# Start of a decoder trunk on eight cores: order and queues of the first loads, and two units computed row by row

**Profiler page.** The page is one execution under the profiler, slowest core; times in us unless marked ns, Lnnn a source line. Parts: engine busy times, 40 slices in busy tenths (PEclk is TensorE's granted clock), DMA queues, the critical chain, the costliest instruction groups (busy, mean ns, idle before and its releaser), DMA issues.

```text
span 828.5 us, 14763 instructions; the slowest of 8 cores (826.2 to 828.5 us)
## 1 busy us (share of the span) xinstructions
PE 797.4 (96%) x4768; PEld 788.3 (95%) x4768; DVE 535.9 (65%) x968; ACT 294.1 (36%) x602; POOL 136.2 (16%) x192
## 2 busy tenths in 40 slices
PE   3899999999999999999999999999999999999994
PEld 2799999999999999999999999999999999999994
DVE  2357778687762477752786868788776236777346
ACT  2632336533330033335542336642343003333332
POOL 1022001701001100006300100450000000000342
PEclk9899999999999999999999999999999999999998
DMA  8559565735434544459549865662542454443605
GB/s 254 175 163 286 137 168 189 235 111 159 150 107 147 184 153 159 136 197 287 184 136 305 255 173 152 205 186 68 155 137 76 135 165 145 133 153 91 189 22 208
DMA packets 33434, 138.06 MB, mean 167 GB/s; under 512 B 3904, under 2 KB 14592, under 8 KB 24000
## 3 DMA queue, kind: packets, MB, share of 16 engines
q0 software_dynamic: 17344, 100.21, 39.1%
q1 hardware_dynamic: 15728, 36.12, 14.4%
q10 hardware_dynamic: 288, 0.79, 0.2%
HBM read 118.88 MB, written 10.03 MB: 156 GB/s over the span
## 4 chain that ended last, share of the span: by engine, by line
PE 86%; DMA 5%; DVE 4%; issue 2%; ACT 1%; DVEq 0%; SPq 0%; POOL 0%; ACTq 0%; POOLq 0%
PE ps L388 40%; PE ps L409 23%; PE ps L414 11%; PE ps L460 6%; PE ps L476 6%; DMA wsl<-w 3%; DMA cbuf<-yfT 2%; DVE X L811 2%; PE ps L373 1%; DVE tmp L926 1%; DVE X L943 1%; PE ps L489 0%; PE ps L485 0%; DVE yfT L881 0%; DVE yfT L936 0%
## 5 line engine op out<-in xcount | busy, mean ns | idle before, releaser
L388 PE MATMUL ps<-hT,wsl 128*128 128x384 f32 (+1 forms) x1152 | 199.8, 332 | 7.2 <-DVE hT L804 6.1
L388 PEld LDWEIGHTS ps<-hT,wsl 128*128 128x128 f32 x1152 | 193.7, 192 | 10.7 <-issue 10.5
L388 PE MATMUL ps<-yfT,wsl 128*128 128x384 f32 (+1 forms) x1176 | 193.5, 324 | 0.6 <-DMA wsl<-w 0.6
L388 PEld LDWEIGHTS ps<-yfT,wsl 128*128 128x128 f32 x1176 | 191.2, 188 | 0.8 <-issue 0.8
L1005 DVE TENSOR_TENSOR X<-X,ps 128x384 f32<-128x384 f32 (+1 forms) x96 | 50.4, 531 | 98.7 <-PE ps L388 72.0
L1211 POOL DMA_DIRECT2D wsl<-w x70 | 37.8, 541 | 464.2 <-PE ps L388 312.7
L414 PE MATMUL ps<-hT,wsl 128*128 128x256 f32 (+1 forms) x608 | 107.2, 308 | 0.0
L414 PEld LDWEIGHTS ps<-hT,wsl 128*128 128x128 f32 x608 | 97.0, 188 | 0.0
L1171 DVE TENSOR_TENSOR wsum<-wsl 128x512 fp32r<-128x512 f32 x76 | 52.2, 687 | 31.6 <-PE ps L409 31.6
L671 ACT ACTIVATE tmp<-ps 128x384 f32<-128x384 f32 x66 | 32.4, 491 | 113.1 <-PE ps L409 108.8
L589 ACT ACTIVATE sq<-X 128x384 fp32r<-128x384 f32 (+1 forms) x96 | 47.0, 504 | 68.3 <-DVE X L1005 42.5
(11 more groups left out here) (93 smaller groups left out, 976.4 us busy)
## 6 DMA issues: line engine op xcount, KB each, us to landing
wsl<-w POOLq DMA_DIRECT2D x70, 1024.0 KB, 6.0
wsl<-wd POOLq DMA_DIRECT2D x28, 704.0 KB, 5.0
xin<-xT SPq DMA_DIRECT2D x10, 768.0 KB, 17.1
X<-xT SPq DMA_DIRECT2D x10, 768.0 KB, 8.3
yT<-X SPq DMA_DIRECT2D x10, 384.0 KB, 2.4
yT<-X SPq DMA_DIRECT2D x4, 768.0 KB, 11.3
hT<-wd POOLq DMA_DIRECT2D x4, 704.0 KB, 11.2
cbuf<-yfT SPq DMA_DIRECT2D x16, 144.0 KB, 15.0
```

Of the source, the lines that this page charges most:

```text
L388: mm = e.matmul(ps[:, k, 0:n1 - n0], weights[:, (kc * mw + m) * 128:(kc * mw + m + 1) * 128], src(bi, kc), start=(kc == 0), stop=(kc == kc ...
```

**Starting point.**

| what | value |
|---|---|
| time of the profiled execution | 830.0 us |
| its span in the profile, slowest core | 828.5 us |
| spans of the 8 cores | 826.2 to 828.5 us |
| granted TensorE clock, mean of the cores | 0.990 to 0.994 |
| TensorE busy | 797.4 us, 96% |
| first squares start (x of block 0 has landed) | 9.14 us |
| x of block 0 (1024 KB), from issue to landing | 7.6 us |

**Reference program.**

```python
h = rmsnorm(x, g_mix)
z = h @ w_in                                # 1024 -> 5*512
b_gate, c_gate, v, glu_val, glu_gate = split(z, 5)
y_a = b_gate * causal_dwconv(c_gate * v, conv_a_w)        # width 3
u_b = glu_val * sigmoid(glu_gate)                         # the first units of the kernel
y_b = silu(layernorm(causal_dwconv(u_b, conv_b_w) + bias))  # width 31
x = x + concat(y_a, y_b) @ w_out
h2 = rmsnorm(x, g_ffn)
x = x + (silu(h2 @ w_gate) * (h2 @ w_up)) @ w_down
y = rmsnorm(x, g_final)
```

**Modification.** Block 0's x is loaded in two halves, the first by the SyncE queue and the second by the ScalarE queue; the parameters follow the first half. GpSimd issues slab 0, slab 1 once both halves have landed, and slabs 2 and 3 once the second half of block 1's x has landed. VectorE also squares rows 5, 6 and 7 of block 1. The units (0,0) and (0,1), the first ones of blocks 0 and 1, take each normalised row into both banks before the next row; the two banks then finish together.

```diff
--- before.py
+++ after.py
@@ -27,7 +27,7 @@
 NB = 3
 NT = 4
 NSQ = 9
-FIRST_ON_VECTOR = (2, 5, 7)
+ON_VECTOR = {(0, 2), (0, 5), (0, 7), (1, 5), (1, 6), (1, 7)}
 NU4 = 3
 NF = 7
 
@@ -277,6 +277,7 @@
 
         bank_of = {}
         sq_of = {}
+        slot_before, before_slot = {}, {}
 
 
         tmp_of, tmp_before, held = {}, {}, {}
@@ -310,7 +311,7 @@
 
         def x_load(g, bi, dc):
 
-            return 2 * bi + (dc // 4 if (g, bi) != (0, 0) else 0)
+            return 2 * bi + dc // 4
 
         def end_slab(dc):
             return hT[:, 1408 * (dc - NSLOT):1408 * (dc - NSLOT + 1)]
@@ -495,6 +496,19 @@
                 unit(slab_glu(g, j), 0, 8, hs, g, "val", (g, j), bi, "val_free", h1)
                 unit(slab_glu(g, j), 1, 8, hs, g, "gate", (g, j), bi, "sig", h1, free=(bi == NB - 1))
 
+            def glu_by_rows(j, bi):
+
+                n0, n1 = GROUPS[0][3][bi]
+                n = slab_glu(0, j)
+                w.wait_ge(*after("slab_in", n))
+                banks = [bank(("val", 0, j, bi), ("val_free", 0, j, bi)), bank(("gate", 0, j, bi), ("sig", 0, j, bi))]
+                for kc in range(8):
+                    w.wait_ge(*after("h", 0, "n1", bi, kc))
+                    for m, k in enumerate(banks):
+                        mm = e.matmul(ps[:, k, 0:n1 - n0], wsl[:, n % NSLOT, (2 * kc + m) * 128:(2 * kc + m + 1) * 128],
+                                      row(hT, 0, bi, kc), start=(kc == 0), stop=(kc == 7))
+                mm.then_inc(sem["mm_glu"], hit("mm_glu", ("val", 0, j, bi), ("gate", 0, j, bi)))
+
             stat(0, "n1", 0)
             for g in range(NG):
                 last_g = g == NG - 1
@@ -503,7 +517,10 @@
                 hs = lambda bi, kc: row(hT, g, bi, kc)
                 ys = lambda bi, kc: yfT[:, kc, GROUPS[g][3][bi][0]:GROUPS[g][3][bi][1]]
                 for i, (j, bi) in enumerate(glu_units(g)):
-                    glu(g, j, bi)
+                    if g == 0 and i in (0, 2):
+                        glu_by_rows(j, bi)
+                    else:
+                        glu(g, j, bi)
                     if i < 2 and g:
                         for b in range(NB):
                             stat(g - 1, "fin", b, 7 * i, 6 + i)
@@ -684,16 +701,21 @@
                 e.activation(buffer(use, n1 - n0), ps[:, bank_of["fg", g, hf, c, SINGLE[g]], 0:n1 - n0], AF.Silu).then_inc(
                     sem["silu_done"], hit("silu_done", use))
 
+            n = GROUPS[0][3][0][1]
+            e.dma_start(out=row(xin, 0, 0, 4, 4), in_=x_d[:, BLOCK_AT[0, 0] + 4 * n:BLOCK_AT[0, 0] + 8 * n]).then_inc(
+                sem["x_in0_1"], hit("x_in0_1", ("x_in", 0, 1), by=16))
             table("natural_log_exp_and_others")
-            for dc in range(8):
-                if dc in FIRST_ON_VECTOR:
-                    square_slot((0, "n1", dc, 0), ("stat", 0, "n1", dc, 0))
-                else:
-                    square(0, "n1", dc, 0)
-            root(0, "n1", 0, bcr)
-            for dc in range(8):
-                square(0, "n1", dc, 1)
-            root(0, "n1", 1, bcr)
+            before_slot.clear()
+            for bi in range(2):
+                for dc in range(8):
+                    if (bi, dc) in ON_VECTOR:
+                        s = square_slot((0, "n1", dc, bi), ("stat", 0, "n1", dc, bi))
+                        slot_before[dc, bi] = before_slot.get(s)
+                    else:
+                        square(0, "n1", dc, bi)
+                        s = sq_of[0, "n1", dc, bi]
+                    before_slot[s] = ("stat", 0, "n1", dc, bi)
+                root(0, "n1", bi, bcr)
             for g in range(NG):
                 last_g = g == NG - 1
                 table("sigmoid_and_others")
@@ -787,11 +809,15 @@
         def dve_program(e, after):
             w = Waits(e)
 
-            def first_square(dc):
-                n0, n1 = GROUPS[0][3][0]
-                w.wait_ge(*after("x_in", 0, x_load(0, 0, dc)))
-                e.tensor_tensor(sq[:, sq_of[0, "n1", dc, 0], 0:n1 - n0], row(xin, 0, 0, dc), row(xin, 0, 0, dc), ALU.mult).then_inc(
-                    sem["sqv_done"], hit("sqv_done", ("sq", 0, "n1", dc, 0)))
+            def first_squares(bi):
+                n0, n1 = GROUPS[0][3][bi]
+                for of, dc in sorted(ON_VECTOR):
+                    if of == bi:
+                        w.wait_ge(*after("x_in", 0, x_load(0, bi, dc)))
+                        if slot_before[dc, bi] is not None:
+                            w.wait_ge(*after(*slot_before[dc, bi]))
+                        e.tensor_tensor(sq[:, sq_of[0, "n1", dc, bi], 0:n1 - n0], row(xin, 0, bi, dc), row(xin, 0, bi, dc), ALU.mult).then_inc(
+                            sem["sqv_done"], hit("sqv_done", ("sq", 0, "n1", dc, bi)))
 
             def apply_h(g, which, bi, dc):
                 n0, n1 = GROUPS[g][3][bi]
@@ -1011,10 +1037,10 @@
             e.memset(epsb[:, :], EPS).then_inc(sem["init_done"], hit("init_done", ("eps",)))
             e.memset(uhl[:, :, :, :].bitcast(F32), 0.0).then_inc(sem["init_done"], hit("init_done", ("u0",)))
             e.memset(cvh[:, :, :], 0.0).then_inc(sem["init_done"], hit("init_done", ("cv0",)))
-            for dc in FIRST_ON_VECTOR:
-                first_square(dc)
+            first_squares(0)
             for dc in range(8):
                 apply_h(0, "n1", 0, dc)
+            first_squares(1)
             for dc in range(8):
                 apply_h(0, "n1", 1, dc)
             for g in range(NG):
@@ -1256,6 +1282,11 @@
             summed = {}
 
             for n in range(NSLOT):
+                if n == 1:
+                    for i in range(2):
+                        w.wait_ge(*after("x_in", 0, i))
+                if n == 2:
+                    w.wait_ge(*after("x_in", 0, 3))
                 load_slab(n)
             for g in range(NG):
                 for j in range(4):
@@ -1313,10 +1344,11 @@
                     for h in range(2):
                         i = 2 * bi + h
                         name = "x_in%d_%d" % (g, i)
-                        d0, rows = (4 * h, 4) if (g, bi) != (0, 0) else (0, 8)
                         if (g, i) != (0, 1):
-                            e.dma_start(out=row(xin, g, bi, d0, rows), in_=x_d[:, at + d0 * n:at + (d0 + rows) * n]).then_inc(
+                            e.dma_start(out=row(xin, g, bi, 4 * h, 4), in_=x_d[:, at + 4 * h * n:at + 4 * (h + 1) * n]).then_inc(
                                 sem[name], hit(name, ("x_in", g, i), by=16))
+                    if (g, bi) == (0, 0):
+                        e.dma_start(out=par[:, :], in_=par_d[:, :]).then_inc(sem["par_in"], hit("par_in", ("par_in",), by=16))
 
             def load_residual(g):
 
@@ -1365,7 +1397,6 @@
                     e.dma_start(out=cbT[32 * q:32 * q + 32, j, 0:P * W].bitcast(F32),
                                 in_=cvo[:, j % 2, q, 0:W].bitcast(F32)).then_inc(sem[name], hit(name, *ends, by=16))
 
-            e.dma_start(out=par[:, :], in_=par_d[:, :]).then_inc(sem["par_in"], hit("par_in", ("par_in",), by=16))
             load_x(0)
             e.dma_start(out=mask[:, :], in_=mask_d[:, :]).then_inc(sem["mask_in"], hit("mask_in", ("mask_in",), by=16))
             e.dma_start(out=wc[:, :, :, :], in_=wc_d.rearrange("r (i m p) -> r i m p", i=16, m=NM)).then_inc(sem["wc_in"], hit("wc_in", ("wc_in",), by=16))
```

**Estimate beforehand.** With TensorE busy 96% of the span, only the start could move, and transfers bound it. Loads 3.5 plus row-by-row 1.5 make 5 us, less about 0.5 in waits: 829.6 - 4.5 = 825.1 us, range 821.5 to 828.8.

**After the run.** Run time stayed within half a per cent, down by 0.3%.

The changed kernel took 828.09 us (median of 25 runs); the kernel before, run beside it, 830.4 us (24 runs). The ratio is 0.997, 95% interval 0.9963 to 0.9977: some 2.5 us faster, where 4.5 were forecast. (Disturbed runs, on which one die had a lower clock, are left out of the ratios.)

The account below looks back on a forecast made before the run.

Parts of the forecast that it names:

- earlier loads: Start of the kernel: block 1's first normalised row comes near 21 us, 3.5 to 4 us earlier; 3.5 us counted.
- The row-by-row unit: Block 1's first unit: both banks on each row, about 6.2 us from row to sigmoid instead of 7.8; 1.5 us.
- slabs 2 and 3 already take part of what block 1's x and slab 1 need: Transfers until slab 1 lands at 20.5 us: two queues share about 334 GB/s, and the later slabs take some of it.
- The forecast's time of 17 us: Landing of block 1's x: 4.5 MB at 0.31 MB/us from 2.5 us on, against 20.75 us before.
- Block 0's x: First unit: x at 7.5 us instead of 9.14, slab 0 at 11, so the unit starts at 12.
- Three of block 1's squares on VectorE: Block 1, from x landed to first normalised row: squares, sums and root take about 3.7 us instead of 4.2.
- The 0.5 us lost in waits behind: After block 1's first unit: about 0.5 us of the 5 us gained is lost in later waits.
- The strongest way to the other side: Slab 1 issued at 8 us, slabs 2 and 3 after 18, lose share to block 2's x, delaying TensorE: 831.5 us.

**Why the prediction was right in direction and wrong in size.**

The forecast was 4.5 us faster, 825.1 us: 3.5 us from earlier loads, 1.5 us from the row-by-row unit, less 0.5. The kernel became 2.5 us faster (ratio 0.997, interval 0.9963 to 0.9977; 828.09 us).

**The main cause of the gain** is that the first unit of block 1 takes each normalised row into both of its banks. With that one unit changed and all else as before the kernel had a ratio of 0.9969 (0.9958 to 0.9981); with all the new loads and squares and no row-by-row unit, 1.0004 (0.9995 to 1.0013).

**The step that failed: "slabs 2 and 3 already take part of what block 1's x and slab 1 need", so that with these slabs held back both land at 17 us; 3.5 us.** It was worth nothing. Block 1's x landed at 20.54 us before and 20.59 after, slab 1 at 20.3 and 20.4 (medians of the cores). At 19.0 us of the kernel before, the GpSimd queue had moved 2.02 to 2.29 MB by core, and slabs 0 and 1 alone are 2.10 MB (2.00 to 2.10 had moved in the changed kernel, where nothing stood behind them): the two slabs behind them, issued by 3.3 us, had taken nothing to 0.2 MB by core, an estimate, or up to 0.6 us of transfer. What little they gave up went to block 2's x. Holding back that x as well brought the landing to 20.43 us only.

The forecast's time of 17 us was wrong by its sum too. It counted 4.5 MB where it is 4.75 (a slab is 1.05 MB), 0.8 us more. It let 0.31 MB/us run from 2.5 us on: that rate is right from 8 us on, but by 8 us it makes 1.7 MB, and the cores had 1.29 before and 1.42 after, about 1 us more. And the landing is reported late: with block 2's x held back 4.72 of the 4.75 MB were there at 19.0 us, 1.4 us before it. Together that is 3.2 of the 3.6 us by which the landing missed. With slab 1 truly moved behind block 1's x, 1 MB fewer, that x landed at 17.1 to 18.4 us; but then slab 1 came at 27.2 to 28.5 us and the ratio was 1.0082. The same MB in another order moves one landing forward and another back, and here both are needed at the same time.

**Block 0's x: 9.14 to 7.5 us forecast, 1.6 us; 8.86 to 7.87 measured (median), 1.0 us,** and not on the path. What of it the second queue gave is not shown: the first half was also issued 0.45 us earlier, and slabs 1 to 3 were held back. The forecast had slab 0 at 11 us and the first unit at 12; slab 0 landed at 15.0 us before and 15.4 after, and the first unit started at 15.24 us before and 15.68 after (medians of the cores). The Trainium skill, "DMA: Bandwidth & Descriptors", section "Issuing engines are not separate DMA queues", says that transfers started from several engines share the same 16 engines and that only the time to initiate them is saved. The traces agree: 0.13 MB more by 8 us, and 5.39 against 5.23 MB by 20.4 us, half a microsecond in all.

**Three of block 1's squares on VectorE: 4.2 to 3.7 us forecast from landing to first row; 4.2 before, 4.5 after.** The squares did get shorter, 1.50 us for VectorE's three where ScalarE took 1.77 for four, but four sums stand in TensorE's order behind unit (1,0), which starts when slab 1 lands, at the same moment as the x. That unit took 2.15 us before and 2.4 after (medians; 3.76 on the slowest core after, all of it at the slow speed). With all sums ahead of that unit the way took 3.6 us, and the ratio was 0.9955 (0.9942 to 0.9968); a gain over the changed kernel is likely and not settled.

**The row-by-row unit: 1.5 us forecast, 2.2 measured** from first row to sigmoid (7.78 to 5.55 us). That both banks on each row save the second bank's time was right. The forecast's 6.2 us for it took the half clock throughout (and its steps don't add up as written: 3.75 us for 16 matmuls of 256 columns scale to 0.35 us each at 384 and 5.6 in all, which with 0.6 makes the 6.2; with the 0.33 and 5.3 that it names it would be 5.9). VectorE makes a row every 0.53 us. Before, TensorE had one matmul for it, and on core 2 the granted clock was 0.50 to 0.55 (1.2 GHz) from 26 to 32 us, on through the second bank's 8 matmuls. With the row-by-row units alone that core stayed at 1.00 (2.4 GHz). But most cores did not keep the clock: it fell in the changed kernel on five of the eight, for 3.4 us, where it had fallen on all eight before, for 6.8 us on seven. Over the cores that is 6.4 us at the half clock before and 2.1 after (mean), in the first 45 us.

The split between order and clock can be estimated from cores with the same 3.4 us at half clock. Bank after bank, three such cores (one of the kernel before, two of the kernel with the new loads alone) took 7.3 to 7.4 us from first row to sigmoid; row by row, the five of the changed kernel took 5.6 to 5.9. So the order is 1.3 to 1.8 of the 2.2 us, and the shorter time at half clock the rest. At the full clock the order would be worth 1.2 us, an estimate: two matmuls instead of nine come behind the last row, at 0.16 us each (1176 of this kind took 193.5 us). The Trainium skill, "TensorE: Matmul & The Clock Gate", section "Loop structure matters more than you think", sets dense matmuls, which keep the clock, against a long wait for a transfer between each and the next, which loses it. Here the waits were for rows and short, 0.24 us between weight loads, and the traces agree in part: 0.50 against 1.00 on core 2, but a fall on five of eight cores even with both banks on each row.

**The 0.5 us lost in waits behind** did not come: the sigmoid of block 1's first unit was 1.9 us earlier, that of (2,1) and the first convolution matmul 2.5. On seven cores before, the half clock lasted until 32 to 35 us, past that first sigmoid on six of them, while in the changed kernel it had ended by 31.5.

**The strongest way to the other side**, slabs held too long, did not come in the changed kernel: slab 2 landed at 30.2 us where 25 was forecast, and still no core's TensorE waited for it. It shows as soon as one more transfer is held. With block 2's x issued only behind block 1's, it ran beside slab 2, which landed at 32.7 us; three cores waited 0.7 to 1.7 us for it and the ratio was 0.9978 (0.9969 to 0.9987).

What stays open: why a landing is reported over a microsecond after nearly the last byte; what of the fall of the clock is the idle 2.2 us before the unit and what its pace; and how the gain divides between order and clock beyond the estimate above, as no run here held the clock and changed the order.

**What to carry to other kernels.**

Where a consumer engine is fed row by row by a slower one, give it the work of all its accumulators for each row; it hides the second accumulation, and here TensorE also spent less time at the half clock (2.1 us against 6.4). Before holding transfers back, count each queue's bytes at the moment of the landing that matters, on all cores: if the later transfers of a queue have moved hardly anything yet, there is hardly anything to win. And look for what stands in program order between a landing and its first use, as the sums behind unit (1,0) do here.

**What the runs showed of the hardware.**

- A transfer on GpSimd's queue started late in these kernels, beside SyncE's transfers. Slab 0 is issued at 1.54 us and no byte of that queue had moved at 6.0 us on any core of the kernel before (0.03 MB by 6.5 on core 5). With slab 1 issued behind block 1's x at 17.78 us (core 5) the queue moved its first bytes between 21.0 and 21.5 us, over 3 us later, while SyncE's transfers went on.
- Of four slabs issued back to back on one queue the last two had moved nothing to 0.2 MB by core, an estimate, a microsecond before the second landed (the queue had moved 2.02 to 2.29 MB at 19.0 us, 2.10 being two slabs; slab 1 landed at 20.3 by the median).
- Bytes and landing are two things: with block 2's x held back 4.72 of 4.75 MB had come by 19.0 us and the landing was at 20.4 (medians of the cores).
- The record of the granted clock starts late, and the views show 1.00 ahead of its first entry. On the slowest core of the changed kernel that entry is at 23.9 us; its first unit, 16 matmuls of 256 columns from 14.3 us, took 3.75 us and its second, from 20.1 us, 3.76. On the other cores the entry is at 19.1 to 22.3 us, and the second unit took 2.14 to 2.53 us.
- Cores of one execution lose the clock for different times in the same unit: 3.4 us on five and none on three in the changed kernel. Why is not shown.
